# The diagonal mask of the selected attention branch: a product with the identity, or an addition on VectorE

## The chip, the core and the metric

The kernel runs on one core of one Trainium2 chip. A core has TensorE (matrix products and transposes, which write to PSUM), VectorE, ScalarE, GpSimd (POOL) and the DMA queues; each works through its own list of instructions in order, and the lists meet only at semaphores. The metric is the device time of one execution in microseconds (us), lower is better.

## What is computed

One layer of a hybrid decoder over 1024 positions: an input projection; sparse attention (8 heads of 64 in 2 groups) beside an mLSTM with 4 heads; an output projection; cross attention over 256 memory rows; a gated feed-forward part with a short convolution; a last normalisation. The change touches the sparse attention alone. Cut to what matters:

```python
s_s = einsum(qg, kg)                     # selected branch; with 16 of 16 blocks chosen: all keys up to the query
mask_s = tok <= tpos                     # causal
p_s = masked_softmax(s_s, mask_s);  o_s = einsum(p_s, vg)
mask_w = (kpos <= tpos) & (kpos > tpos - WINDOW) & (kpos >= 0)      # window branch, 512 keys
p_w = masked_softmax(s_w, mask_w);  o_w = einsum(p_w, vw)
p_c = masked_softmax(s_c, mask_c);  o_c = einsum(p_c, vc)           # compressed keys, 63 of them
o = gb[..., 0:1] * o_c + gb[..., 1:2] * o_s + gb[..., 2:3] * o_w
```

`SEL_TOPK` is 16 and there are 1024 / 64 = 16 blocks of keys, so each query's selected branch holds every block, and its mask is the causal one.

## The kernel before

**Jobs.** Queries go in blocks of 128. A job is one block of queries of one group: `JOB_BLOCKS` takes for group 0 the blocks 0, 7, 1, 6, 2, 5, 3, 4 and for group 1 the reverse way 4, 3, 5, 2, 6, 1, 7, 0. Each job has two parts: `br` 0, the selected branch, with all key blocks up to the diagonal (query block i has i + 1 of them, so 128 to 1024 columns), and `br` 1, the window branch with at most 5 key blocks and 64 compressed keys beside them. Each part has four heads (`GH`). That makes 16 x 2 x 4 = 128 heads of scores, 64 in each branch. "A job of the selected branch" means here the four heads of its first part.

**The way of one head.** TensorE (`score_head`) multiplies queries and keys in two products for each 512 columns (L1231, L1232; high and low part of the queries), then adds the mask: the identity `ident_r` times `mask_diag` (0 on and below the diagonal, -1e30 above) is accumulated on the last 128 columns of the scores (L1234). The window branch has a second mask at its old edge (`mask_edge`, also L1234) and the compressed keys (L1238 to L1240). VectorE (`shift_head`) waits for `head_scored` and takes the negated row maximum from PSUM (L2450; for compressed keys L2452). ScalarE (`exp_head`) writes exp(score - maximum) to SBUF and the row's sum beside it (L1776). VectorE inverts the sum (L2462), GpSimd scales the probabilities with it and the gate (L915, L919).

**The way of one block of keys.** When a branch's four heads are scaled, each block of 128 keys is turned: four transposes on TensorE (L1260), a rounded copy on ScalarE (`pt_hi`, L1796), the rest on VectorE (`pt_lo`, L2258), and two products with the values (L1281, L1282). At a job's end the sums are copied (L1804), turned back (L1251) and added into `o_nsa` (L1791, L2475).

**What sets the order.** The list `NSA_ORDER` is worked out before the program is built; all engines follow it. It puts a head's scores and up to three turned blocks by turns, with the turning at least `T_LAG` = 2560 columns of probabilities behind the scores. The scores of two heads fit in PSUM at a time (banks 0 to 3): `score_head(j)` waits for `head_exped` of head j - 2. Turned blocks have two banks (4, 5): `turn_block(k)` waits for `block_low` of block k - 2. The sums of a job use banks 6 and 7. While the first heads are scored, TensorE also does a late piece of the query projection (`fill_queries`, L1066 to L1070).

What stands behind the maximum on VectorE in the list is, by turns, the reciprocal of an earlier head and the `pt_lo` of the turned block. After the last block TensorE waits until `block_low` is complete, and VectorE goes on with the head norms of the attention. The masks are made once at the start by GpSimd (`masks_ready`).

Of the kernel before, what the change touches and what calls it, by code (L numbers as in the profile page):

```python
# [5 lines left out]
FP32 = mybir.dt.float32  # L6
FP32R = mybir.dt.float32r
ACT = mybir.ActivationFunctionType
ALU = mybir.AluOpType
# [3 lines left out]
P = 128  # L13
# [4 lines left out]
HALF = 512  # L18
# [49 lines left out]
def part_of(s):  # L68

    g, i = JOB_BLOCKS[s // 2]  # L70
    br = s % 2
    first = 0 if br == 0 else max(0, i - WT)
    return g, i, br, first, i + 1 - first
# [226 lines left out]
def build(nc, x_rows, mem, w_tiles, params, cmp_first, cmp_second, gate_bias, final_gain, out):  # L300
    ctx = ExitStack()
    with ctx:
# [5 lines left out]
        def at(name, offset, shape, dt=FP32):  # L308
            size = 4
            for s in shape[1:]:  # L310
                size *= s
            assert BASE + offset + size <= END, (name, BASE + offset + size - END)
            return nc.alloc_sbuf_tensor_at(name, shape, dt, offset=BASE + offset)
# [76 lines left out]
        mask_diag = at("mask_diag", o + 1536, [P, P], FP32R)  # L390
# [26 lines left out]
        c = FREE + 20 * KB + 32  # L417
# [617 lines left out]
        def _(pe):  # L1035
# [169 lines left out]
            def score_head(j):  # L1205

                s, hd = j // GH, j % GH
                job = s // 2
                g, i, br, first, blocks = part_of(s)
                if br == 0 and hd == 0:  # L1210
                    q_loaded[job % 2].add(4)
                    pe.wait_ge(q_loaded[job % 2].sem, q_loaded[job % 2].value())
                if j >= 2:
                    pe.wait_ge(head_exped.sem, j - 1)
                else:
                    pe.wait_ge(chunk_freed.sem, chunk_done.value(2 - 2 * j))
                if hd == 0 and job == 0:
                    pe.wait_ge(t('keys_ready').sem, 2 + 2 * br)
                n = blocks * P
                qa, qb = q_st[job % 2][:, 0, hd, :], q_st[job % 2][:, 1, hd, :]  # L1220
                bank = (FIRST_BANK + 2 * j) % 4
                for c in range(0, n, HALF):
                    m = min(HALF, n - c)
                    o = ps[:, bank + c // HALF, 0:m]
                    at_key = first * P + c
                    masks = []
                    if c <= n - P < c + HALF:
                        masks.append((n - P - c, mask_diag))
                    if br == 1 and i >= WT and c == 0:
                        masks.append((0, mask_edge))  # L1230
                    mm(o, qa, k_a[br][:, g, at_key:at_key + m], start=True, stop=False)  # L1231
                    last = mm(o, qb, k_a[br][:, g, at_key:at_key + m], start=False, stop=not masks)  # L1232
                    for z, (a, mask) in enumerate(masks):
                        last = mm(ps[:, bank + c // HALF, a:a + P], ident_r[:, :], mask[:, :],  # L1234
                                  start=False, stop=z == len(masks) - 1)
                if br == 1:
                    o = ps[:, bank + 1, P:P + DH]
                    mm(o, qa, kc_a[:, g, :], start=True, stop=False)  # L1238
                    mm(o, qb, kc_a[:, g, :], start=False, stop=False)
                    last = mm(o, ident_r[:, :], mask_cmp[:, i, :], start=False, stop=True)  # L1240
                last.then_inc(head_scored.sem, head_scored.up())
# [44 lines left out]
            for what, z in NSA_ORDER:  # L1286
                if what == "s":
                    score_head(z)
                    if z in FILL_AT:
                        c, k = FILL_AT[z]  # L1290
# [174 lines left out]
            for what, h, i in MEM_ORDER:  # L1465
# [11 lines left out]
                elif what == "f":  # L1477
                    z, c, k0, k1 = EARLY[i]
# [736 lines left out]
        def _(dve):  # L2215
# [16 lines left out]
            vector_chain, x_exp_ready, x_split = t("vector_chain"), t("x_exp_ready"), t("x_split")  # L2232
# [3 lines left out]
            tt, ts, stt = dve.tensor_tensor, dve.tensor_scalar, dve.scalar_tensor_tensor  # L2236
# [207 lines left out]
            def shift_head(j):  # L2444

                _, i, br, _, n = part_of(j // GH)
                n *= P
                flat = ps_flat[:, (FIRST_BANK + 2 * j) % 4 * HALF:((FIRST_BANK + 2 * j) % 4 + 2) * HALF]
                dve.wait_ge(head_scored.sem, j + 1)
                ins = dve.tensor_reduce(nsa_shift[:, j % 8, br:br + 1], flat[:, 0:n], AX.X, ALU.max, negate=True)  # L2450
                if br == 1:
                    ins = dve.tensor_reduce(nsa_shift[:, j % 8, 0:1], flat[:, 5 * P:5 * P + DH], AX.X, ALU.max,  # L2452
                                            negate=True)
                ins.then_inc(head_shifted.sem, head_shifted.up())
# [578 lines left out]
```

## Time and profile before

| what | value |
|---|---|
| time, median of 3 runs | 1747.2 us |
| the three runs | 1742.52, 1747.2, 1748.35 us |
| the profiled execution, first to last instruction | 1742.3 us |
| TensorE busy | 1682.1 us (97%) |
| TensorE weight loads | 1406.2 us (81%) |
| VectorE busy | 1229.0 us (71%) |
| ScalarE busy | 729.4 us (42%) |
| GpSimd busy | 881.1 us (51%) |
| attention scores and sums | 142 to 448 us |

The page gives the profiled execution's span and no other time of it; the lowest of the runs is 0.2 us above the span. PE is TensorE, PEld its weight loads, DVE VectorE, ACT ScalarE. Matmuls are pipelined and the end of a row is modelled: a row of 0.40 us may be followed by the next one's start 0.23 us later, so the distance from start to start tells more than the length. PEclk is TensorE's granted clock as a share of 2.4 GHz; its two levels are 1.00 and 0.50.

### The profile page before, as it was taken

What the parts mean: (1) busy time and instruction counts of PE and PEld (TensorE: products, weight loads), DVE (VectorE), ACT (ScalarE), POOL (GpSimd) and SP (SyncE); (2) the same over time, 40 slices, a digit from 0 to 9 for tenths busy, and PEclk for the clock granted to TensorE, in tenths of its full rate; (3) what the DMA queues carried; (4) which work ended last, traced back from release to release, by engine and by line L of the source; (5) the groups of instructions that cost most, each with busy time, mean ns of one, the idle gap of its engine ahead of it and who ended that gap; (6) DMA issues with size and microseconds to landing.
All of it is one profiled execution on the core that took longest, in us unless ns stands there. A gap on an engine that the chain in (4) does not pass through costs nothing.

```text
span 1742.3 us, 23240 instructions
## 1 busy us (share of the span) xinstructions
PE 1682.1 (97%) x8496; PEld 1406.2 (81%) x8496; DVE 1229.0 (71%) x1654; ACT 729.4 (42%) x1367; POOL 881.1 (51%) x671
## 2 busy tenths in 40 slices
PE   7998899998999999999999999999999999999997
PEld 6886788887788888889888787878888888877886
DVE  6764578776777877546554535878888878789965
ACT  5113577876233134115332314343444444443444
POOL 3342345443422421430412544379988788779841
PEclk9999899999999999999999999999999999999999
DMA  5230111110111113224201142234543454685332
GB/s 197 68 103 25 49 33 29 34 29 25 45 41 37 59 38 109 97 97 159 84 25 36 49 145 86 78 121 164 188 157 127 139 167 148 246 297 174 126 124 97
DMA packets 80334, 176.51 MB, mean 101 GB/s; under 512 B 7836, under 2 KB 24412, under 8 KB 80096
## 3 DMA queue, kind: packets, MB, share of 16 engines
q1 hardware_dynamic: 67944, 135.71, 23.5%
q10 hardware_dynamic: 12280, 39.34, 6.0%
q8 instruction: 68, 1.11, 0.3%
q14 instruction: 42, 0.34, 0.1%
HBM read 136.21 MB, written 38.81 MB: 100 GB/s over the span
## 4 chain that ended last, share of the span: by engine, by line
PE 56%; DVE 15%; POOL 12%; ACT 8%; issue 8%; DMA 1%; ACTq 0%; SPq 0%; POOLq 0%; DVEq 0%
PE ps L1066 13%; PE ps L1070 13%; PE ps L1069 13%; DVE x_t L2845 4%; PE ps L1260 3%; POOL sum_s L977 2%; ACT x_t L2086 2%; PE ps L1342 2%; POOL w_lo L971 2%; POOL w_lo L1027 2%; PE ps L1231 2%; PE ps L1281 2%; PE ps L1282 1%; DVE x_t L2874 1%; PE ps L1232 1%
## 5 line engine op out<-in xcount | busy, mean ns | idle before, releaser
L1066 PE MATMUL ps<-h_hi,w_hi 128*128 128x512 f32 x1060 | 418.3, 395 | 8.1 <-POOL h_lo L955 3.2
L1069 PE MATMUL ps<-h_lo,w_hi 128*128 128x512 f32 x1060 | 413.9, 390 | 0.0
L1070 PE MATMUL ps<-h_hi,w_lo 128*128 128x512 f32 x1060 | 413.8, 390 | 0.0
L882 POOL TENSOR_TENSOR w_hi<-w_raw,ones 128x1024 fp32r<-128x1024 f32 x52 | 109.3, 2101 | 516.3 <-PE ps L1066 433.5
L1066 PEld LDWEIGHTS ps<-h_hi,w_hi 128*128 128x128 f32 x1060 | 199.5, 188 | 57.4 <-ACT p_sum L2055 8.5
L1070 PEld LDWEIGHTS ps<-h_hi,w_lo 128*128 128x128 f32 x1060 | 199.5, 188 | 42.2
L1069 PEld LDWEIGHTS ps<-h_lo,w_hi 128*128 128x128 f32 x1060 | 199.6, 188 | 39.6
L915 POOL TENSOR_SCALAR probs<-probs,nsa_inv,gate_sig 128x640 f32<-128x640 f32 (+7 forms) x128 | 100.3, 783 | 178.6 <-DVE nsa_inv L2462 178.6
L2845 DVE SCALAR_TENSOR_TENSOR x_t<-ps,par,x_t 128x1023 f32<-128x1023 f32 x84 | 107.7, 1282 | 72.7 <-ACT x_t L2086 71.2
L2258 DVE TENSOR_TENSOR pt_lo<-ps,pt_hi 128x512 fp32r<-128x512 f32 (+1 forms) x148 | 101.7, 688 | 59.3 <-ACT pt_hi L1796 57.4
L887 POOL TENSOR_TENSOR w_lo<-w_raw,w_hi 128x1024 fp32r<-128x1024 f32 x52 | 139.6, 2685 | 4.0
L1796 ACT ACTIVATE pt_hi<-ps 128x512 fp32r<-128x512 f32 (+1 forms) x148 | 87.8, 596 | 51.7 <-PE ps L1260 51.0
L1260 PE MATMUL ps<-ident,probs 128*128 128x128 f32 (+1 forms) x592 | 97.7, 290 | 11.5 <-POOL probs L915 6.7
L1776 ACT ACTIVATE probs<-ps,nsa_shift 128x640 f32<-128x640 f32 (+7 forms) x128 | 89.7, 701 | 41.4 <-DVE nsa_shift L2450 22.6
L2450 DVE TENSOR_REDUCE nsa_shift<-ps 128x1 f32<-128x640 f32 (+7 forms) x128 | 88.9, 698 | 22.2 <-PE ps L1240 15.7
L1260 PEld LDWEIGHTS ps<-ident,probs 128*128 128x128 f32 (+1 forms) x592 | 66.4, 143 | 25.4 <-issue 11.1
L1231 PE MATMUL ps<-k_a,q_st 128*128 128x512 f32 (+3 forms) x192 | 70.2, 365 | 9.8 <-ACT probs L1776 5.3
L2258 DVE TENSOR_TENSOR z_lo<-h_part,z_hi 128x512 fp32r<-128x512 f32 x40 | 59.1, 1492 | 12.0 <-ACT z_hi L2133 12.0
L971 POOL TENSOR_TENSOR w_lo<-w_raw,w_hi 128x512 fp32r<-128x512 f32 x38 | 52.3, 1377 | 29.9 <-ACT w_hi L2073 29.9
L1281 PE MATMUL ps<-pt_hi,v_hl 128*128 128x512 f32 x132 | 65.3, 495 | 0.0
L1232 PE MATMUL ps<-k_a,q_st 128*128 128x512 f32 (+3 forms) x192 | 65.0, 345 | 0.0
L2686 DVE TENSOR_TENSOR x_t<-ps,x_t 128x1024 f32<-128x1024 f32 x16 | 19.5, 1222 | 64.0 <-PE ps L1070 63.9
(385 smaller groups left out, 4199.6 us busy)
## 6 DMA issues: line engine op xcount, KB each, us to landing
w_raw<-in_w_tiles SPq DMA_DIRECT2D x109, 512.0 KB, 3.4
w_raw<-in_w_tiles SPq DMA_DIRECT2D x55, 256.0 KB, 3.0
s_new<-in_w_tiles SPq DMA_DIRECT2D x44, 256.0 KB, 4.2
z_dram<-x_t ACTq DMA_DIRECT2D x21, 512.0 KB, 2.9
b<-z_dram SPq DMA_DIRECT2D x33, 256.0 KB, 3.8
q_st<-q_dram SPq DMA_DIRECT2D x64, 128.0 KB, 2.9
x_dram<-x_t ACTq DMA_DIRECT2D x14, 512.0 KB, 2.6
t_dram<-t_new ACTq DMA_DIRECT2D x22, 256.0 KB, 5.0
```

The lines of the kernel that those rows point to most:

```text
L882: pool.tensor_tensor(w_hi[s][:, :], w_raw[s][:, :], ones[:, :].to_broadcast([P, KT * P]), ALU.mult).then_inc(w_hi_made.sem, w_hi_made.up())
L887: pool.tensor_tensor(w_lo[s][:, :], w_raw[s][:, :], w_hi[s][:, :].bitcast(FP32), ALU.subtract).then_inc(weights_split.sem, weights_split.up())
L915: ins = pool.tensor_scalar(row, row, nsa_inv[:, j % 8, br:br + 1], gate_sig[:, i, 3 * h + 1 + br:3 * h + 2 + br], ALU.mult, ALU.mult)
L1066: ins = mm(out_ap, whi, x_hi, start=first, stop=False)
L1069: mm(out_ap, whi, x_lo, start=False, stop=False)
L1070: return mm(out_ap, wlo, x_hi, start=False, stop=last)
L1231: mm(o, qa, k_a[br][:, g, at_key:at_key + m], start=True, stop=False)
L1260: last = transpose(ps[0:width, 4 + k % 2, hd * P:hd * P + P], probs[:, at_p:at_p + width], ident[:, :])
L1281: mm(o, v, pt_hi[k % 3][0:e, :], start=br == 0 and a == 0, stop=False)
L1776: ins = f(probs[:, P_AT[j]:P_AT[j] + n], flat[:, 0:n], ACT.Exp, bias=nsa_shift[:, j % 8, br:br + 1], accum_out=nsa_sums[:, j % 8, br:br + 1])
L2258: return tt(out_lo, src, hi.bitcast(FP32), ALU.subtract)
L2845: ins = stt(fc[p][i][:, k:SEQ], ps_flat[:, b:b + SEQ - k], conv_f[:, FTAPS - 1 - k, n:n + 1], fc[p][i][:, k:SEQ], ALU.mult, ALU.add)
```

## The change

In the selected branch TensorE no longer adds the diagonal mask. VectorE adds it in PSUM, to the last 128 columns of the head's scores, ahead of the maximum, and waits for its own addition before it takes the maximum. The window branch keeps both of its masks on TensorE.

```diff
@@ score_head, TensorE
-                    if c <= n - P < c + HALF:
+                    if br == 1 and c <= n - P < c + HALF:
                         masks.append((n - P - c, mask_diag))
@@ shift_head, VectorE
                 dve.wait_ge(head_scored.sem, j + 1)
+                if br == 0:
+                    own = flat[:, n - P:n]
+                    tt(own, own, mask_diag[:, :].bitcast(FP32), ALU.add).then_inc(vector_chain.sem, vector_chain.up())
+                    dve.wait_ge(vector_chain.sem, vector_chain.value())
                 ins = dve.tensor_reduce(nsa_shift[:, j % 8, br:br + 1], flat[:, 0:n], AX.X, ALU.max, negate=True)
```

Lines behind the addition move down by four: L2450 of before is L2454 after, L2462 is L2466.

TensorE, group 1, query block 3 (four key blocks, the job from 312.6 us of the trace), two of its heads; `k_a_89` are the selected branch's keys, `q_st_93` the queries:

```order
@@ -1191,5 +1155,4 @@
 L1231 MATMUL ps<-k_a_89,q_st_93 128x512
 L1232 MATMUL ps<-k_a_89,q_st_93 128x512
-L1234 MATMUL ps<-mask_diag,ident_r 128x128
 L1260 MATMUL ps<-ident,probs 128x128 x4
 L1281 MATMUL ps<-pt_hi_96,vc_hl 128x512
@@ -1197,5 +1160,4 @@
 L1231 MATMUL ps<-k_a_89,q_st_93 128x512
 L1232 MATMUL ps<-k_a_89,q_st_93 128x512
-L1234 MATMUL ps<-mask_diag,ident_r 128x128
 L1260 MATMUL ps<-ident,probs 128x128 x4
 L1281 MATMUL ps<-pt_hi_94,v_hl 128x512
```

Of each head the product with `mask_diag` is gone; the transposes of the next block follow the scores directly.

VectorE in the same job, before; in brackets the semaphores that a row waits for:

```order
L2258 TENSOR_TENSOR pt_lo_98<-ps,pt_hi_95 128x512 [waits block_high]
L2450 TENSOR_REDUCE nsa_shift<-ps 128x1 [waits head_scored]
L2462 RECIPROCAL nsa_inv<-nsa_sums 128x1 [waits probs_scaled,head_exped]
L2258 TENSOR_TENSOR pt_lo_99<-ps,pt_hi_96 128x512 [waits block_high]
L2450 TENSOR_REDUCE nsa_shift<-ps 128x1 [waits head_scored]
L2462 RECIPROCAL nsa_inv<-nsa_sums 128x1 [waits probs_scaled,head_exped]
```

and after:

```order
L2258 TENSOR_TENSOR pt_lo_98<-ps,pt_hi_95 128x512 [waits block_high]
L2452 TENSOR_TENSOR ps<-ps,mask_diag 128x128 [waits head_scored]
L2454 TENSOR_REDUCE nsa_shift<-ps 128x1 [waits vector_chain]
L2466 RECIPROCAL nsa_inv<-nsa_sums 128x1 [waits probs_scaled,head_exped]
L2258 TENSOR_TENSOR pt_lo_99<-ps,pt_hi_96 128x512 [waits block_high]
L2452 TENSOR_TENSOR ps<-ps,mask_diag 128x128 [waits head_scored]
L2454 TENSOR_REDUCE nsa_shift<-ps 128x1 [waits vector_chain]
L2466 RECIPROCAL nsa_inv<-nsa_sums 128x1 [waits probs_scaled,head_exped]
```

Each head's wait for its scores has moved to the new addition, and the maximum waits for that addition; reciprocals and low parts keep their places, each one row further behind.

## Rows read from the trace of the kernel before

**Rows 1.** The page's first line: length of the profiled execution and its instructions.

```profile
span 1742.3 us, 23240 instructions
```

**Rows 2.** Busy time of the engines: middle of the attention stage, and whole.

```profile
core 0: us, PE busy (x) PEld busy (x) DVE busy (x) ACT busy (x) POOL busy (x), PEclk, DMA share, GB/s
229.00:381.00 152.00, 148.50 (x975) 127.05 (x975) 120.62 (x274) 119.65 (x315) 77.04 (x110) 1.00 0.10 30
...
sum 306.00, PE 281.90 PEld 235.41 DVE 209.47 ACT 209.51 POOL 128.34; mean PE 93.97 PEld 78.47 DVE 69.82 ACT 69.84 POOL 42.78
```

**Rows 3.** The chain of waits from 142 to 448 us, shares by line.

```profile
by line: PE ps L1260 19.7%; PE ps L1231 9.4%; PE ps L1281 9.3%; PE ps L1282 8.5%; issue 7.9%; PE ps L1232 7.9%; ACT pt_hi L1796 5.3%; DVE nsa_shift L2450 4.6%; ACT probs L1776 4.5%; DVE pt_lo L2258 2.9%; PE ps L1234 2.9%; PE ps L1251 2.1%; 
```

**Rows 4.** Who waited for whom, 142 to 448 us (us in total, times, longest).

```profile
ACT probs L1776 <- DVE nsa_shift L2450: 22.6, 26, 2.5
...
PEld ps L1231 <- ACT probs L1776: 9.7, 17, 1.8
```

**Rows 5.** TensorE in order of time: start us, us, engine, line, operation.

```profile
316.40 0.40 PE L1231 MATMUL ps<-k_a,q_st 128*128 128x512 f32 x1
...
316.87 0.23 PE L1234 MATMUL ps<-mask_diag,ident_r 128*128 128x128 f32 x1
316.93 0.60 PE L1260 MATMUL ps<-ident,probs 128*128 128x128 f32 x4
...
317.84 0.43 PE L1231 MATMUL ps<-k_a,q_st 128*128 128x512 f32 x1
```

**Rows 6.** VectorE in order of time, same step; in brackets idle time before.

```profile
315.96 0.68 DVE L2450 TENSOR_REDUCE nsa_shift<-ps 128x1 f32<-128x512 f32 x1
...
317.08 0.69 DVE L2258 TENSOR_TENSOR pt_lo<-ps,pt_hi 128x512 fp32r<-128x512 f32 x1 [0.37 <-ACT pt_hi L1796]
```

**Rows 7.** Line L2601: duration in ns, least, median and most.

```profile
L2601 DVE TENSOR_TENSOR tri<-ps,u_conv x32: 278/291/292, 494.8 to 682.8; 128x128 f32<-128x128 f32 x32
```

**Rows 8.** VectorE in order of time, three operations later in the program.

```profile
1297.73 0.69 DVE L2854 TENSOR_TENSOR ps<-ps,p_sum 128x512 f32<-128x512 f32 x1
1298.33 0.69 DVE L2856 TENSOR_TENSOR ps<-ps,v_sum 128x512 f32<-128x512 f32 x1
1299.05 1.23 DVE L2837 TENSOR_TENSOR ps<-ps,r_bc 128x1024 f32<-128x1024 f32 x1
```

**Rows 9.** Busy time in eleven jobs of the selected branch, same columns.

```profile
229.30:234.40 5.10, 4.14 (x30) 3.62 (x28) 4.26 (x12) 4.20 (x11) 2.53 (x5) 1.00 0.06 16
240.60:250.40 9.80, 9.80 (x65) 8.35 (x64) 7.68 (x15) 7.27 (x16) 6.05 (x7) 1.00 0.19 51
262.20:268.40 6.20, 5.85 (x36) 4.68 (x37) 5.70 (x15) 4.82 (x12) 3.40 (x5) 1.00 0.01 3
275.40:283.80 8.40, 8.40 (x56) 7.14 (x55) 6.76 (x15) 6.87 (x17) 4.25 (x7) 1.00 0.21 60
295.20:304.00 8.80, 8.71 (x57) 7.03 (x56) 6.96 (x16) 6.56 (x15) 4.75 (x6) 1.00 0.04 11
312.60:318.90 6.30, 6.16 (x38) 5.00 (x38) 5.42 (x13) 5.93 (x16) 3.18 (x6) 1.00 0.25 72
328.30:338.10 9.80, 9.54 (x62) 7.54 (x60) 7.72 (x16) 7.67 (x16) 4.10 (x5) 1.00 0.06 17
347.40:353.00 5.60, 4.47 (x30) 3.90 (x30) 4.44 (x12) 5.23 (x16) 3.24 (x5) 1.00 0.23 67
360.60:371.40 10.80, 10.65 (x68) 8.86 (x67) 8.88 (x17) 8.76 (x18) 4.57 (x6) 1.00 0.16 45
381.40:386.00 4.60, 3.42 (x24) 2.81 (x24) 3.34 (x12) 3.70 (x14) 2.57 (x5) 1.00 0.35 99
187.20:194.80 7.60, 5.97 (x25) 5.61 (x26) 3.41 (x11) 3.23 (x10) 2.89 (x5) 0.55 0.06 18
```

**Rows 10.** Chain in order of time, two maxima: start us, us, what.

```profile
142.11 0.30 DVE nsa_shift L2450
...
420.98 0.29 DVE nsa_shift L2450
```

## The prediction

> **What bounds the kernel now.** I read first the windows table of the attention stage, then the chain of waits there, then the waits, then TensorE and VectorE in order of time. The program is 1742.3 us long [rows 1], and the change touches the 306 us between 142 and 448 us. In them TensorE is busy 281.90 us, VectorE 209.47 and ScalarE 209.51 [rows 2]. The stage isn't even: from 229 to 381 us VectorE is busy 120.62 of 152 us, 79%, and ScalarE about as long. So the reader is to see three engines that are all near full, TensorE ahead. The chain of waits says the same: its largest lines are TensorE's (L1260, L1231, L1281, L1282, L1232), but VectorE's maximum L2450 holds 4.6%, 14.1 us, and the product with the masks, L1234, 2.9%, 8.9 us [rows 3]. ScalarE waits 22.6 us for L2450, and TensorE's next scores (weight load of L1231) 9.7 us for the exponentials behind it [rows 4]: only two heads of scores fit in PSUM. In order of time the middle looks like this: TensorE goes from product to product with no gap, one head and one block of keys in 1.43 us (L1231 at 316.40, the next at 317.84) [rows 5], while VectorE does a maximum, a reciprocal and a low part in that time and is idle for 0.37 us of the step [rows 6].
>
> **What is removed.** 64 of 160 mask products, one for each of the 64 heads of the selected branch (8 query blocks, 2 groups, 4 heads). A row's 0.23 us is mostly pipeline. What the queue gives back is the distance to the next start: L1234 at 316.87, L1260 at 316.93, 0.06 us [rows 5]. The chain agrees: 8.9 us over 160 products is 0.056 each [rows 3]. So 64 x 0.06 = 3.8 us of TensorE; a bound from above is the time of one whole row, 0.23 x 64 = 15, which the pipelining excludes here; the value taken is 3.8. It is worth this only where TensorE is what ends last.
>
> **What is added.** 64 additions over 128x128 on VectorE, PSUM and SBUF into PSUM, each with a wait of VectorE on its own result ahead of the maximum. The trace has no such addition, but it has neighbours: L2601, a tensor_tensor over 128x128 from PSUM and SBUF, takes 291 ns at the median, between 278 and 292 [rows 7]; writing to PSUM costs nothing more (0.69 us for 512 columns into PSUM at L2856, 0.69 into SBUF at L2258) [rows 6, 8]. The wait is seen in the same rows: L2856 starts 0.60 us after L2854, that is 0.09 ahead of its end, where nothing is awaited; L2837, which needs L2856's result, starts 0.72 us after it, 0.03 behind its end [rows 8]. So the addition takes the maximum's place and the maximum starts 0.29 + 0.03 = 0.32 us later: 64 x 0.32 = 20.5 us of VectorE. Bounds for one head: 0.19 (278 ns less the overlap of 0.09, if the wait cost nothing) and 0.40; I take 0.32, since the pair L2856, L2837 is the same pattern on the same memory.
>
> The trace puts 0.12 us on a dependent pair against an independent one. The Trainium skill (VectorE: DVE Perf Modes, section on the DRAIN) says that a semaphore between two VectorE operations costs nothing extra, as the next one waits for the pipe to empty anyway. By that rule the addition would cost 0.20 us and the 64 of them 12.8. The rows here contradict it, and the sum goes by the rows.
>
> **What is queued behind the new wait.** Behind the addition and its wait stand on VectorE the head's maximum, then a reciprocal (POOL waits for it, with slack of 2560 columns of probabilities, so it costs nothing) and the low part of a turned block (L2258). Behind the maximum stands ScalarE's exponential, and behind that TensorE's scores two heads on. Behind L2258 stands TensorE's next turn and the sum of the block. So the 0.32 us goes into both loops that feed TensorE.
>
> **Who pays, job by job.** One job of the selected branch (four heads) gets 1.28 us more of VectorE. Its idle time can't be filled wholly, as each step passes PE, ScalarE and VectorE in turn. The densest job shows how far: 5.70 busy of 6.20 us, 92%, at 262.2 us; I take 90% for a job pressed by VectorE alone. A job then lasts (busy + 1.28)/0.9 if that is more than now [rows 9]: 229.3 us: 6.16 for 5.1, +1.06; 240.6: +0.16; 262.2: 7.76 for 6.2, +1.56; 275.4: +0.53; 295.2: +0.36; 312.6: 7.44 for 6.3, +1.14; 328.3: +0.20; 347.4: +0.76; 360.6: +0.49; 381.4: +0.53. Sum 6.8 us. At 92% it would be 5.1, at 100% (only the jobs of two to four blocks are over) 1.8. The jobs that pay are the thin ones, where a head has few columns and the fixed part of each VectorE operation counts most. In these jobs the 0.06 us of TensorE is worth nothing, as VectorE ends last.
>
> The other six jobs (four before 229 us, two after 395) come out under 0.1 us each, as VectorE has room: the one from 187.2 us is busy 3.41 of 7.6 [rows 9]. In the six the maximum of the selected branch stands on the chain of waits 5 times, first at 142.11 and last at 420.98 us [rows 10]: 5 x 0.32 = +1.6. TensorE's saving there, 24 x 0.06 = 1.4, I count at 60%, since the five largest lines of TensorE's own hold 54.8% of the chain [rows 3] and smaller ones the rest: -0.9. Net +0.7.
>
> Sum: 6.8 + 0.7 = +7.5, rounded down to **+7 us**, as the branch with a window, which follows each job, has idle time on VectorE that takes up a piece. Behind 448 us everything starts when the last block is low, so the stage's delay goes whole into the end. The profiled execution has a span of 1742.3 us; the lowest of three runs is 1742.5, so what lies around the span is some 0.2 us, and the median, 1747.2, is 4.9 us above it: runs differ among themselves by 5.8 us. I add the difference to the median: 1747.2 + 7 = **1754 us**.
>
> **Rivals.** (1) *VectorE's work is hidden and TensorE's relief shows.* For it: in the jobs of six and seven blocks VectorE has about 2 us idle (240.6 and 360.6 us) [rows 9], more than 1.28; TensorE is busy 148.5 of 152 us in the middle [rows 2]. Against it: in the jobs from 229.3, 262.2 and 312.6 us only 0.84, 0.50 and 0.88 us are idle [rows 9], less than 1.28. It decides from the point where the low part waits for ScalarE anyway (0.37 us at 317.08 [rows 6]) longer than 0.32 in nearly each step. Then the stage gains up to 3.8 us: 1743 us. With part of it hidden, up to +2: 1749.
>
> The weight loads say something on this too: 235.41 us of 306 are weight load, 77%, against 68% for VectorE [rows 2]. The Trainium skill (Perfetto Trace Analysis, Identifying the Most-Contended Engine) would have TensorE judged by that share, and the most contended engine relieved first. By that rule the change goes the right way, and the result would be that of rival 1. In the stage as a whole the rows bear out TensorE as the first; in the thin jobs they don't (4.68 of weight load against 5.70 of VectorE at 262.2 us [rows 9]), which is why I give it less.
>
> (2) *The delay is latency, and all of it shows.* Every head's 0.32 us goes through the loop scores, maximum, exponential, scores two heads on: +20.5, less 3.8 of relief, +17: 1764 us; without the relief 1768. For it: ScalarE's 22.6 us of waiting for the maximum [rows 4]. Against it: that is 26 waits of 128 heads, and the chain takes the selected branch's maximum only 14 times of 64 (the first and the last stand in [rows 10]).
>
> (3) *The clock.* Where TensorE waits more, its granted clock could fall to the lower level (1.2 GHz of 2.4) in further stretches. The trace shows the price: the two-block job at 187.2 us, at a mean clock of 0.55, lasts 7.6 us, the like job at 381.4 us, at 1.00, lasts 4.6 [rows 9]: 3.0 us for one. Two more such stretches beside the forecast's +7: 1760 us. For it: that early job shows that the stage can fall to it. Against it: from 229 to 381 us, where most of the loss is forecast, the clock stands at 1.00 [rows 2].
>
> **Chances.** The forecast, VectorE ending last in the thin jobs (+2 to +12): 0.50. Rival 1 (-4 to +2): 0.25. Rival 2 (+12 to +21): 0.12. Rival 3: 0.13. What a measurement of this kernel can tell from no change is 0.3%, 5.2 us: 1742.0 to 1752.4. Faster than that is only the foot of rival 1 with the scatter of the runs: 0.05. Within: the rest of rival 1 and the lower third of the forecast: 0.37. Slower: 0.58. The range must take in rival 1 to nearly its end and rival 2 to its likeliest point, and leaves out a tenth on each side: 1744 to 1765 us; the forecast's own range is 1749 to 1759.
>
> **What would show it.** In the profile after: 64 additions of 0.28 to 0.30 us, and the maximum 0.03 us behind each; L1234 with 96 products left. The selected job of query block 3 (now 6.20 and 6.30 us) at 7.3 to 7.8; those of blocks 6 and 7 changed by less than 0.6. VectorE's busy time in the stage up by 18 to 21 us, its share in the thin jobs at 90% or more. On the chain L2450's share up and L1234's down to about 1.7%; the waits of ScalarE for the maximum up from 22.6, TensorE's weight loads waiting longer for L2258 and for the exponentials. The prediction is wrong in its sum if the thin jobs keep their length (rival 1), in its reach if the wide jobs get longer by over 1 us each (rival 2), and in its mechanism if the early and late parts of the stage carry the loss at a lower granted clock (rival 3).

## The result, and the profile after

The kernel after takes **1754.16 us** (median of 4 runs, 1753.23 to 1757.56), the kernel before 1745.53 us on the same chip (4 runs, 1742.52 to 1748.35). The ratio is 1.0057 with a 95% interval of 1.0045 to 1.007: slower by 9.9 us, between 8 and 12. (The ratio is estimated from all runs and isn't the quotient of the two medians, which differ by 8.6 us.) The forecast was 1754.0 us, 7 us above a starting point of 1747.2. That the two absolute numbers agree to 0.2 us is luck: by the medians the loss was 1.6 us larger than forecast (by the ratio 2.9), and the starting point was 1.7 us too high.

The page's first lines, after:

```profile
span 1752.8 us, 23176 instructions
...
PE 1678.4 (96%) x8432; PEld 1396.8 (80%) x8432; DVE 1242.8 (71%) x1718; ACT 729.7 (42%) x1367; POOL 882.1 (50%) x671
```

The span is 10.5 us longer than in [rows 1], with 64 products and their 64 weight loads fewer and 64 VectorE instructions more. The same run's time is 1754.51 us, so 1.7 us lie around the span; the prediction had put that at 0.2.

**Where the loss lies.** The addition of the last sum into `o_nsa` starts at 448.02 us before and at 458.77 after: 10.8 us later, and nothing behind it adds to that. To place it inside the stage I use a stretch that can be found in every kernel: from the first selected maximum of group 0's block 2 to the first one of group 1's block 7. It holds 40 of the 64 heads of the selected branch and the ten selected jobs that the forecast charged, and in all but two of the kernels below (e7 and e8, 0.99) its granted clock is 1.00. The stretch is read from one profile of each kernel; how much it varies between executions wasn't measured, so differences of a few tenths of a us in it carry no weight. Its ends, in VectorE's rows of after:

```profile
229.77 0.56 DVE L2454 TENSOR_REDUCE nsa_shift<-ps 128x1 f32<-128x384 f32 x1
...
403.51 1.22 DVE L2454 TENSOR_REDUCE nsa_shift<-ps 128x1 f32<-128x1024 f32 x1
```

The same stretch as a window, before:

```profile
229.30:395.50 166.20, 160.19 (x1052) 136.39 (x1051) 129.54 (x302) 129.80 (x350) 82.99 (x122) 1.00 0.11 31
```

and after, with the middle, five selected jobs (group 0 block 3, group 1 blocks 3, 5, 6, 7) and the whole stage (the last line sums three windows, 142 to 459 us); columns as in [rows 2]:

```profile
229.80:403.50 173.70, 160.22 (x1009) 131.53 (x1010) 138.84 (x340) 129.66 (x350) 82.48 (x121) 1.00 0.10 30
...
229.00:381.00 152.00, 141.66 (x892) 116.74 (x891) 123.73 (x297) 114.24 (x300) 73.27 (x104) 1.00 0.10 29
...
264.80:271.70 6.90, 5.64 (x34) 4.14 (x33) 6.28 (x16) 4.69 (x11) 3.04 (x5) 1.00 0.01 2
317.40:324.00 6.60, 6.38 (x37) 4.67 (x36) 6.08 (x15) 5.58 (x16) 3.18 (x5) 1.00 0.20 58
333.40:343.80 10.40, 9.49 (x57) 7.17 (x55) 8.40 (x16) 7.44 (x16) 4.00 (x5) 1.00 0.04 13
367.30:379.10 11.80, 10.94 (x66) 8.80 (x65) 9.56 (x19) 8.63 (x17) 4.30 (x5) 1.00 0.12 36
403.50:418.40 14.90, 12.02 (x60) 8.92 (x59) 10.42 (x19) 8.39 (x15) 4.51 (x5) 0.89 0.19 55
...
sum 317.00, PE 280.09 PEld 227.46 DVE 225.33 ACT 209.66 POOL 128.27; mean PE 93.36 PEld 75.82 DVE 75.11 ACT 69.89 POOL 42.76
```

The stretch grew by 7.6 us (166.15 to 173.74), and the part of the stage ahead of it by 0.45. The rest, 2.7 us, lies behind it. The reader should stop at two rows. The block-3 jobs were 6.2 and 6.3 us long in [rows 9] and are 6.9 and 6.6: longer, but far from the 7.8 and 7.4 of the forecast. The block-5 and block-6 jobs were 9.8 and 10.8 and are 10.4 and 11.8: the block-6 job has lost 1.0 us although VectorE is idle for 2.2 of its 11.8 us. TensorE's busy time in the stretch is the same as before, 160.2 us, in a stretch 7.6 us longer.

**The chain and the waits.** By-line shares of the chain from 142 to 448 us, after:

```profile
by line: issue 14.7%; PE ps L1260 13.9%; DVE nsa_shift L2454 8.3%; PE ps L1231 7.0%; ACT pt_hi L1796 6.9%; PE ps L1281 6.1%; DVE pt_lo L2258 5.8%; PE ps L1282 5.5%; PE ps L1232 5.3%; ACT probs L1776 5.3%; DVE ps L2452 2.1%; ACT probs L1779 
```

TensorE's five largest lines held 54.8% in [rows 3] and hold 37.8% now. The maximum went from 4.6% to 8.3%, the low part L2258 from 2.9% to 5.8%, the addition itself is 2.1%, and "issue" (time for which the chain names no instruction) went from 7.9% to 14.7%. The chain has moved from TensorE towards VectorE and ScalarE.

Who waits for whom, 142 to 458 us, after (us in total, times, longest):

```profile
ACT probs L1776 <- DVE nsa_shift L2454: 38.9, 44, 2.9
PEld ps L1260 <- DVE pt_lo L2258: 18.2, 28, 1.4
PEld ps L1231 <- ACT probs L1776: 18.2, 22, 2.2
...
PE ps L1231 <- ACT probs L1776: 11.1, 15, 1.8
...
PE ps L1260 <- DVE pt_lo L2258: 7.2, 12, 1.0
DVE ps L2452 <- PE ps L1232: 4.8, 5, 1.9
```

ScalarE's wait for the maximum was 22.6 us in 26 cases and TensorE's for the exponential 9.7 us in 17 [rows 4]. They are now 38.9 us in 44 cases and 18.2 us in 22. All 26 waits of before and all 44 of after belong to the 64 heads of the selected branch: a head of the window branch is released by the maximum of its compressed keys, a line of its own.

**One step of a wide job.** The additions, and four operations of VectorE in group 1's block 5 (start us, us):

```profile
L2452 DVE TENSOR_TENSOR ps<-ps,mask_diag x64: 270/289/300, 142.0 to 432.2; 128x128 f32<-128x128 f32 x64
```

```profile
338.46 0.28 DVE L2452 TENSOR_TENSOR ps<-ps,mask_diag 128x128 f32<-128x128 f32 x1
338.78 0.96 DVE L2454 TENSOR_REDUCE nsa_shift<-ps 128x1 f32<-128x768 f32 x1
339.65 0.68 DVE L2258 TENSOR_TENSOR pt_lo<-ps,pt_hi 128x512 fp32r<-128x512 f32 x1
340.25 0.29 DVE L2452 TENSOR_TENSOR ps<-ps,mask_diag 128x128 f32<-128x128 f32 x1
```

ScalarE and TensorE at the same place:

```profile
339.83 0.90 ACT L1776 ACTIVATE probs<-ps,nsa_shift 128x768 f32<-128x768 f32 x1 [1.51 <-DVE nsa_shift L2454]
```

```profile
340.39 0.66 PE L1260 MATMUL ps<-ident,probs 128*128 128x128 f32 x4 [0.66 <-DVE pt_lo L2258]
```

The maximum starts 0.04 us behind the addition's end. It ends at 339.74, and ScalarE, which starts at 339.83, has then stood for 1.51 us. Behind the maximum stands the low part, for which TensorE stands 0.66 us. The chain through this job says the same. Before (328 to 338 us):

```profile
by line: PE ps L1260 23.0%; PE ps L1281 15.9%; PE ps L1282 14.2%; PE ps L1231 12.5%; PE ps L1232 10.5%; ACT probs L1776 10.0%; DVE pt_lo L2258 7.0%; ACT pt_hi L1796 5.0%; PE ps L1234 1.8%; issue 1.6%; ACTq L1795 0.2%
```

The maximum isn't on it at all; TensorE ends last. And after (333 to 344 us):

```profile
by line: issue 32.5%; DVE nsa_shift L2454 17.5%; DVE pt_lo L2258 12.2%; ACT pt_hi L1796 11.5%; ACT probs L1776 6.9%; PE ps L1260 6.0%; ACT o_turn L1804 4.5%; PE ps L1281 3.9%; DVE ps L2452 3.8%; PE ps L1251 3.0%; DVE nsa_inv L2466 2.8%; PE 
```

Now the maximum has 17.5%, the low part 12.2%, and L1260 6.0%. Near a third is "issue", and most of that isn't idle time. One of its pieces:

```profile
339.99 0.65 issue
```

It lies inside ScalarE's exponential shown above, which runs from 339.83 to 340.73. The job has five such pieces, 3.1 of its 3.6 us of "issue": three beside a running exponential and two beside a running low part. So they belong to ScalarE and VectorE.

### The profile page after: what moved, and what is told of

The parts are those of the page before. It is cut to its first block, busy times and chain, and to the rows that moved or that the text cites. A ratio compares the mean times of both kernels' runs of the same rounds, so it can differ in the third digit from the quotient of the medians.

```text
span 1752.8 us, 23176 instructions
## 1 busy us (share of the span) xinstructions
PE 1678.4 (96%) x8432; PEld 1396.8 (80%) x8432; DVE 1242.8 (71%) x1718; ACT 729.7 (42%) x1367; POOL 882.1 (50%) x671
## 4 chain that ended last, share of the span: by engine, by line
PE 52%; DVE 17%; POOL 12%; issue 9%; ACT 9%; DMA 1%; SPq 1%; ACTq 0%; POOLq 0%; DVEq 0%
PE ps L1066 13%; PE ps L1070 13%; PE ps L1069 13%; DVE x_t L2849 4%; PE ps L1260 3%; POOL sum_s L977 2%; ACT x_t L2086 2%; POOL w_lo L971 2%; POOL w_lo L1027 2%; DVE x_t L2878 1%; DVE nsa_shift L2454 1%; PE ps L1342 1%; POOL spare_lo L1027 1%; POOL s_new L997 1%; PE ps L1231 1%
## 5 line engine op out<-in xcount | busy, mean ns | idle before, releaser
L2258 DVE TENSOR_TENSOR pt_lo<-ps,pt_hi 128x512 fp32r<-128x512 f32 (+1 forms) x148 | 101.5, 686 | 57.1 <-ACT pt_hi L1796 56.2
L1776 ACT ACTIVATE probs<-ps,nsa_shift 128x640 f32<-128x640 f32 (+7 forms) x128 | 89.9, 703 | 60.4 <-DVE nsa_shift L2454 38.9
L1260 PE MATMUL ps<-ident,probs 128*128 128x128 f32 (+1 forms) x592 | 98.0, 291 | 16.9 <-DVE pt_lo L2258 7.2
L2454 DVE TENSOR_REDUCE nsa_shift<-ps 128x1 f32<-128x640 f32 (+7 forms) x128 | 90.1, 704 | 16.7 <-PE ps L1240 14.4
L1260 PEld LDWEIGHTS ps<-ident,probs 128*128 128x128 f32 (+1 forms) x592 | 68.1, 142 | 34.4 <-DVE pt_lo L2258 18.2
L1231 PE MATMUL ps<-k_a,q_st 128*128 128x512 f32 (+3 forms) x192 | 70.2, 366 | 16.3 <-ACT probs L1776 11.1
L2258 DVE TENSOR_TENSOR z_lo<-h_part,z_hi 128x512 fp32r<-128x512 f32 x40 | 58.7, 1483 | 12.6 <-ACT z_hi L2133 12.6
L1231 PEld LDWEIGHTS ps<-k_a,q_st 128*128 128x128 f32 x192 | 37.1, 193 | 36.0 <-ACT probs L1776 18.2
```

What stands on the lines that cost most here:

```text
L1260: last = transpose(ps[0:width, 4 + k % 2, hd * P:hd * P + P], probs[:, at_p:at_p + width], ident[:, :])
L1776: ins = f(probs[:, P_AT[j]:P_AT[j] + n], flat[:, 0:n], ACT.Exp, bias=nsa_shift[:, j % 8, br:br + 1], accum_out=nsa_sums[:, j % 8, br:br + 1])
L2258: return tt(out_lo, src, hi.bitcast(FP32), ALU.subtract)
```

## Experiments

Two theories. **List**: the loss is the length of VectorE's list, 0.32 us per head, which shows where VectorE is full (the thin jobs of two to four key blocks); this is the forecast. **Latency**: the loss is the delay of the maximum within the loop scores, maximum, exponential, scores two heads on, whatever the job's width; this is rival 2's mechanism (rival 2 also has the whole of the delay show). Beside them stand the relief of TensorE (rival 1) and the clock (rival 3).

All results in one table: time against the kernel before on the same chip (the ratio again from all runs; it differs from the medians' by up to 0.0017), and from each profile the length of the stretch, VectorE's busy time in it, and ScalarE's waiting for the maximum of the main scores (142 to 458 us: us in total, times).

| kernel | median us | ratio (95%) | stretch us | VectorE busy | ScalarE waits |
|---|---|---|---|---|---|
| before | 1745.53 | 1 | 166.2 | 129.5 | 22.6, 26 |
| after | 1754.16 | 1.0057 (1.0045 to 1.007) | 173.7 | 138.8 | 38.9, 44 |
| e1_relief | 1742.53 | 0.9989 (0.9977 to 1.0002) | 165.4 | 129.3 | 20.0, 25 |
| e2_both | 1752.44 | 1.0064 (1.0042 to 1.0086) | 173.7 | 138.9 | 39.9, 45 |
| e3_thin | 1748.22 | 1.0029 (1.0017 to 1.0041) | 168.9 | 133.8 | 28.6, 34 |
| e4_wide | 1749.14 | 1.0039 (1.0024 to 1.0053) | 171.0 | 134.6 | 33.6, 37 |
| e5_front | 1752.21 | 1.0043 (1.0029 to 1.0057) | 172.9 | 138.6 | 33.0, 38 |
| e6_behind | 1744.96 | 1.0004 (0.9995 to 1.0013) | 168.2 | 137.0 | 24.8, 35 |
| e7_fused | 1749.02 | 1.0016 (1.0007 to 1.0026) | 169.3 | 130.4 | 26.0, 27 |
| e8_ring64 | 1745.78 | 1.0008 (0.9999 to 1.0018) | 169.0 | 129.9 | 24.0, 25 |
| e9_split | 1742.77 | 0.9992 (0.9983 to 1.0001) | 165.9 | 129.4 | 31.5, 34 |
| e10_double | 1774.36 | 1.0171 (1.0151 to 1.0191) | 183.8 | 149.9 | 56.0, 51 |

The kernel before had medians of 1744.2 us beside e1 to e4, 1744.57 beside e5 to e8, and 1744.15 beside e9 and e10.

### The two halves of the change, each alone

e1 takes the product away and adds nothing, so it leaves the selected branch unmasked; e2 adds on VectorE and keeps the product.

```diff
@@ e1_relief, against after
-                if br == 0:
+                if False:
                     own = flat[:, n - P:n]
@@ e2_both, against after
-                    if br == 1 and c <= n - P < c + HALF:
+                    if c <= n - P < c + HALF:
```

> Neither engine adds the diagonal mask in the selected branch (its scores are left unmasked): TensorE's relief alone, without VectorE's addition. By the forecast (the relief counts only where TensorE ends last, 64 x 0.06 = 3.8 us at most): 1 to 4 us under the kernel before, ratio 0.998 to 0.9995. If latency of the path scores, maximum, exponential is what the stage is made of, the relief also shortens it by 0.06 us per head on the path: the same size, so this run fixes what the relief is worth, not which theory holds.

> TensorE keeps its product with the mask in the selected branch and VectorE adds it as well (the mask counts twice, and the result is the same): the addition without the relief. If the relief in the changed kernel was worth nothing, since VectorE ends last: the time of the changed kernel, +8 to +10 us over before. If the relief still counted there: 1 to 4 us more than that, +10 to +14 us.

The stretch in e1 and in e2:

```profile
228.14:393.51 165.37, 157.92 (x1010) 131.78 (x1008) 129.28 (x301) 130.01 (x350) 83.45 (x122) 1.00 0.11 31
```

```profile
229.52:403.23 173.71, 162.70 (x1050) 135.95 (x1049) 138.88 (x340) 129.72 (x350) 82.66 (x121) 1.00 0.10 30
```

The relief alone is worth 0.8 us in the stretch and 1.7 us in the whole (by the medians), with an interval that includes zero. In e2 TensorE is busy 2.5 us longer than in after and the stretch is as long (173.71 and 173.74 us). So with the addition in place no relief shows there, and the addition is the whole loss; in the whole e2 is 8.2 us above before and after 8.6, by the medians.

### Thin jobs or wide jobs

e3 puts the addition only in jobs of up to four key blocks, e4 only in those of five and more; the others keep the product. Half of the stretch's 40 selected heads are thin.

```diff
@@ e3_thin, against after (score_head, shift_head)
-                    if br == 1 and c <= n - P < c + HALF:
+                    if (br == 1 or i >= 4) and c <= n - P < c + HALF:
-                if br == 0:
+                if br == 0 and n <= 4 * P:
@@ e4_wide, against after
-                    if br == 1 and c <= n - P < c + HALF:
+                    if (br == 1 or i < 4) and c <= n - P < c + HALF:
-                if br == 0:
+                if br == 0 and n > 4 * P:
```

> The addition on VectorE only in the jobs of one to four key blocks (32 of 64 heads); the wide jobs keep the product on TensorE. By my forecast the thin jobs carry the loss: +5 to +7 us. By the rival (latency in the wide jobs, as the profile of the changed kernel hints, where jobs of six to eight blocks grew by 0.7 to 2.2 us): +2 to +3 us.

> The addition on VectorE only in the jobs of five to eight key blocks (32 of 64 heads). By my forecast, in which wide jobs pay little: +1 to +2 us. By the rival, latency in the wide jobs: +6 to +7 us.

The stretch, thin and wide:

```profile
229.18:398.07 168.89, 159.82 (x1028) 133.77 (x1028) 133.81 (x319) 129.77 (x350) 82.65 (x121) 1.00 0.11 30
```

```profile
227.90:398.85 170.95, 160.50 (x1033) 134.18 (x1031) 134.62 (x323) 129.46 (x350) 82.88 (x122) 1.00 0.11 30
```

Thin: +2.7 us in the stretch. Wide: +4.8. Together 7.5, against the change's own 7.6, so the two parts add up. In the whole, by the medians, thin costs 4.0 and wide 4.9 us (5.1 and 6.8 by the ratios), so the medians of both lie between what the forecast and the rival had them do. The forecast had 5.1 for the thin jobs (1.06 + 1.56 + 1.14 + 0.76 + 0.53) and 1.7 for the wide ones. This is where it failed, and List fails with it: VectorE was busy 7.72 of 9.8 us in the block-5 job [rows 9], and the job still got longer.

### The same work ahead of the maximum or behind it

Both kernels keep the product and give VectorE one extra 128x128 addition per selected head, from two SBUF tiles into a spare one, on which nothing waits but the next of its kind. Only its place differs.

```diff
@@ e5_front, against before (shift_head)
                 dve.wait_ge(head_scored.sem, j + 1)
+                if br == 0:
+                    dve.wait_ge(vector_chain.sem, vector_chain.value())
+                    tt(spare[:, :], mask_diag[:, :].bitcast(FP32), mmask[:, :], ALU.add).then_inc(vector_chain.sem, vector_chain.up())
                 ins = dve.tensor_reduce(nsa_shift[:, j % 8, br:br + 1], flat[:, 0:n], AX.X, ALU.max, negate=True)
@@ e6_behind, against before
                 ins.then_inc(head_shifted.sem, head_shifted.up())
+                if br == 0:
+                    dve.wait_ge(vector_chain.sem, vector_chain.value())
+                    tt(spare[:, :], mask_diag[:, :].bitcast(FP32), mmask[:, :], ALU.add).then_inc(vector_chain.sem, vector_chain.up())
```

> TensorE keeps the product with the mask; in the selected branch VectorE does an addition of the same size over two SBUF tiles into a spare tile, ahead of the maximum, and waits for nothing of it. It stands in the maximum's way and in VectorE's list, but the wait for its result is gone (the 0.12 us that the trace of before put on a dependent pair). If the wait is a third of the cost: +6 to +8 us where the run with both masks gave +11. If position and length are all: as that run, +10 to +12, up to the length of the SBUF addition, which its profile will show.

> The same spare addition, but behind the maximum: ScalarE's exponential no longer waits for it, only VectorE's own list (reciprocal and low part behind it) is longer. If the loss is VectorE's list (the low part of the turned block comes late, TensorE's turn waits): nearly the same as the run ahead of the maximum, within 2 us. If it is the path scores, maximum, exponential, scores two heads on: less than half of it, +2 to +4 us.

The stretch, front and behind:

```profile
231.03:403.97 172.94, 161.87 (x1051) 135.91 (x1048) 138.56 (x342) 130.28 (x350) 83.80 (x121) 1.00 0.10 30
```

```profile
228.48:396.67 168.19, 160.82 (x1051) 136.26 (x1049) 136.98 (x342) 130.18 (x350) 83.11 (x122) 1.00 0.11 30
```

This pair decides between the two theories. VectorE does the same 342 instructions in both and is busy 9.0 and 7.4 us longer than before. Ahead of the maximum that costs 6.8 us, behind it 2.0. The whole times say the same from more runs: 7.6 us above before against 0.4 by the medians, with intervals far apart. The mean of the extra operation is 343 ns in front and 328 behind, 0.6 us over 40 heads at those means, so its length doesn't explain the 4.8 us between them. What does is who stands behind it: in front it delays the maximum and hence ScalarE; behind it delays only the reciprocal, the low part or a later maximum. ScalarE's waits in e5 and in e6:

```profile
ACT probs L1777 <- DVE nsa_shift L2454: 33.0, 38, 2.7
```

```profile
ACT probs L1777 <- DVE nsa_shift L2451: 24.8, 35, 2.5
```

e5 also bears on the price of the new wait. Two VectorE rows of e5, in the block-3 job of group 1:

```profile
318.30 0.28 DVE L2453 TENSOR_TENSOR spare<-mask_diag,mmask 128x128 f32<-128x128 f32 x1
318.50 0.68 DVE L2454 TENSOR_REDUCE nsa_shift<-ps 128x1 f32<-128x512 f32 x1
```

Without a wait between them the maximum starts 0.20 us after the addition starts, in after 0.32 (338.46, 338.78). Yet after is only 0.8 us longer in the stretch than e5, where 40 x 0.12 would be 4.8. Some of e5's spare additions took much longer than their 281 ns (up to 1.52 us), so over the stretch's 40 heads the distances from addition to maximum sum to 11.0 us in e5 and to 12.9 in after, and only 1.9 us lie between them. What the wait costs the kernel isn't separated cleanly.

### A fused pass, with its control

e7 does mask and maximum in one VectorE pass for jobs of up to six blocks, against a bf16 row of zeros with the mask at its end. The row needs 1.5 KB of SBUF, taken from the probabilities (64 in place of 66 x 128 columns); e8 is the kernel before with that smaller buffer.

```diff
@@ e7_fused, against after (shift_head; exp_head takes scale -1 for these)
-                if br == 0:
-                    own = flat[:, n - P:n]
-                    tt(own, own, mask_diag[:, :].bitcast(FP32), ALU.add).then_inc(vector_chain.sem, vector_chain.up())
-                    dve.wait_ge(vector_chain.sem, vector_chain.value())
-                ins = dve.tensor_reduce(nsa_shift[:, j % 8, br:br + 1], flat[:, 0:n], AX.X, ALU.max, negate=True)
+                if br == 0 and n <= 6 * P:
+                    ins = dve.tensor_tensor_reduce(
+                        out=flat[:, 0:n], in0=flat[:, 0:n], in1=mask_row[:, 6 * P - n:], scale=-1.0, scalar=3e38,
+                        op0=ALU.add, op1=ALU.min, accum_out=nsa_shift[:, j % 8, br:br + 1])
+                else:
+                    ins = dve.tensor_reduce(nsa_shift[:, j % 8, br:br + 1], flat[:, 0:n], AX.X, ALU.max, negate=True)
@@ e8_ring64, against before
-P_COLS = 66 * P
+P_COLS = 64 * P
```

> For jobs of one to six key blocks (48 heads) the mask is added within the pass that takes the extreme (one tensor_tensor_reduce, add and minimum, scale -1, the exponential with scale -1), so VectorE has no instruction more and no wait; jobs of seven and eight blocks keep the product; the ring of probabilities is 64 blocks in place of 66 to make room for the mask row. If the loss is VectorE's extra instruction: no loss against the kernel with the shorter ring and the product, and TensorE's relief of 48 x 0.06 = 2.9 us at most: -2 to 0 us against that kernel. If the fused pass is slower for each column than a plain reduction, the loss comes back in the wide jobs: +3 us or more.

> The kernel before with a ring of 64 blocks for the probabilities in place of 66: the control for the fused kernel. The order list shifts a little; no theory here needs it to change the time: within 2 us of before.

VectorE's groups by shape in e7 (busy us, mean ns):

```profile
L2459 DVE TENSOR_REDUCE nsa_shift<-ps 128x1 f32<-128x640 f32 x32 | 26.0, 813 | 7.3 <-PE ps L1243 7.3
...
L2455 DVE DVE_READ_ACCUMULATOR2_ANT nsa_shift<- 128x1 f32 x48 | 6.8, 141 | 0.0
L2455 DVE CUSTOM_DVE_ANT_0 ps<-ps,mask_f 128x640 f32<-128x640 f32 x8 | 6.6, 820 | 0.0
```

The fused pass over 640 columns takes 820 ns and a plain maximum 813. The read of its result, 141 ns, begins before the pass has ended:

```profile
298.65 0.82 DVE L2455 CUSTOM_DVE_ANT_0 ps<-ps,mask_f 128x640 f32<-128x640 f32 x1
299.39 0.14 DVE L2455 DVE_READ_ACCUMULATOR2_ANT nsa_shift<- 128x1 f32 x1
```

The result is there 0.88 us behind the start, 0.07 later than a plain maximum's, where the separate addition makes it 0.32 later. The stretch in e7 and in e8:

```profile
229.27:398.58 169.31, 160.24 (x1015) 132.86 (x1013) 130.44 (x337) 130.14 (x350) 83.40 (x122) 0.99 0.11 30
```

```profile
228.81:397.79 168.98, 161.89 (x1051) 136.93 (x1049) 129.94 (x301) 129.86 (x350) 82.95 (x122) 0.99 0.11 30
```

The stretch is 169.3 us against 169.0 of the control: the mask is on VectorE in all but four of the stretch's 40 heads (query block 6 of group 1 keeps the product), and the loss is gone there. In the whole time e7 is 3.2 us above e8, more than was expected, with intervals that overlap (1.0007 to 1.0026, 0.9999 to 1.0018). Its last sum starts 1.1 us behind e8's (451.97 against 450.84 us); what lengthens the rest, where the two have the same instructions, isn't known. So the fused form avoids most of the loss, but no gain on the kernel before is shown.

### A shorter way to the exponential, and a longer one

e9 is the kernel before, where in the window branch with up to four key blocks the main maximum is reported before that of the compressed keys is taken. e10 adds the mask twice.

```diff
@@ e9_split, against before (shift_head; exp_head waits for small_shifted ahead of the compressed keys)
+                early = br == 1 and n <= HALF
+                if early:
+                    ins.then_inc(head_shifted.sem, head_shifted.up())
                 if br == 1:
                     ins = dve.tensor_reduce(nsa_shift[:, j % 8, 0:1], flat[:, 5 * P:5 * P + DH], AX.X, ALU.max,
                                             negate=True)
-                ins.then_inc(head_shifted.sem, head_shifted.up())
+                done = t("small_shifted") if early else head_shifted
+                ins.then_inc(done.sem, done.up())
@@ e10_double, against after
                     dve.wait_ge(vector_chain.sem, vector_chain.value())
+                    tt(own, own, mask_diag[:, :].bitcast(FP32), ALU.add).then_inc(vector_chain.sem, vector_chain.up())
+                    dve.wait_ge(vector_chain.sem, vector_chain.value())
```

> The kernel before, with VectorE's step ahead of the exponential made shorter in another place: in the window branch of jobs with up to four key blocks (32 heads) the maximum of the main scores is reported before the maximum of the compressed keys is taken (0.13 us each, 4.2 us in all), so ScalarE may begin earlier; nothing is computed less. If the path maximum, exponential, scores two heads on carries the loss of the changed kernel (some 60% of what is put on it shows): 1 to 3 us faster than before. If only the length of VectorE's list counted: no change, as the list is the same.

> The changed kernel with the mask added twice on VectorE, each addition waited for (the result is the same). One addition costs +10 us in all. If it is latency on a path with some slack used up by the first: the second costs at least as much, +12 to +16 more, so +22 to +26 over before. If the cost of the first was a one-time fit of the order and VectorE still had room: +5 to +9 more.

(ScalarE's 31.5 us in e9's line of the table take in waits that stood at the compressed keys' maximum before.) e9 shortens the stretch by 0.3 us and the whole by 1.4 (medians), with an interval that includes zero: a better version isn't shown. e10's stretch, and its waits for the maximum (142 to 458 us):

```profile
230.90:414.71 183.81, 162.22 (x1010) 131.84 (x1011) 149.89 (x381) 130.18 (x351) 82.33 (x120) 1.00 0.10 28
```

```profile
ACT probs L1776 <- DVE nsa_shift L2456: 56.0, 51, 3.1
```

Were all of it to show, each addition would cost 40 x 0.32 = 12.8 us in the stretch. The first costs 7.6, 59% of that, the second 10.1, 79%. The price per head rises with what is already there, which fits a path whose slack the first addition has in part used up. In the whole e10 is 30.2 us above before by the medians, more than the 22 to 26 expected; in its profile the last sum starts at 473.67 us, 25.7 later than before's and 14.9 later than after's.

## Why the prediction held in its total, and where it failed

The total held because errors cancelled. Inside the stretch the jobs were to cost 6.8 us and cost 7.6, but that sum is made of thin jobs charged too much by 2.4 us and wide jobs charged too little by 3.1; the outer jobs were charged 2.5 us too little.

**What is added: right.** The additions take 289 ns at the median (270 to 300), forecast 291, and the maximum starts 0.03 to 0.04 us behind their end: 0.32 us per head. L2601 gave the length, and the pair L2856, L2837 the wait.

The Trainium skill (VectorE: DVE Perf Modes, "The DRAIN you can't avoid") has a semaphore between two VectorE operations cost nothing extra, from a comparison of eight copies with and without. The traces here don't agree: 0.32 us from start to start with the wait, 0.20 at the median without it in e5, for operations of nearly the same length (289 and 281 ns). They agree with another sentence of that section, which the prediction left out: a next operation that isn't held back starts earlier.

**What is removed: little, as forecast.** In the stretch the forecast gave the relief nothing, and with the addition in place nothing shows (173.74 against 173.71 us); even alone it is 0.8 there. The 0.9 us credited to the six outer jobs can't be told from the clock: e2, which keeps the product, ends the stage 3.0 us earlier than after. The share of the chain was divided by all 160 products, but only 107 pieces of the chain are mask products, 0.083 us each; the 0.06 us of a product is better seen in e2, where 40 products keep TensorE busy for 2.5 us.

By the share of weight loads the Trainium skill (Perfetto Trace Analysis, Identifying the Most-Contended Engine) would have had TensorE relieved first. e1 shows what that was worth: 1.7 us of at most 3.8 in the whole, with an interval that includes zero, against 9.9 us for the change with the work put on VectorE.

**Who pays: this step failed.** The forecast took a job's length as (busy + 1.28)/0.9, so that only jobs in which VectorE was already full would pay. It misses both ways. The thin jobs cost 2.7 us for 5.1: the block-3 job of group 1 is busy 6.08 of 6.6 us now, 92%, as its gaps shrank (the 0.37 us of [rows 6] is 0.22 now); and from a job's first maximum on only three of its four additions stand, as the first one delays the part ahead of it. The wide jobs cost 4.8 us for 1.7. Their 20% of idle VectorE time isn't slack; the reading that fits is that in it VectorE waits for its turn in a loop. What the forecast called "busy" and "idle" is an average over a job; what decides is whether the operation delayed is the one that the next engine stands waiting for, and ScalarE stood waiting for the maximum of 26 of the 64 selected heads before the change. e5 and e6 show this with the work held the same.

**Rival 2 had the mechanism, not the size.** It let every head's 0.32 us show, 12.8 us in the stretch; 7.6 show. The prediction's first argument against it misread a row: the 26 waits were set against 128 heads, but all of them belong to the 64 selected ones, 41%. The second, that the maximum was seldom on the chain before, looked at one chain: in the block-5 job the maximum was not on it at all, and 0.32 us per head was enough to bring it there at 17.5%. Being off the chain says nothing about how far off.

**The outer jobs.** Forecast +0.7 us, measured +3.2: +0.5 ahead of the stretch and +2.7 behind it. Of these some 1.6 us are the clock: the block-7 job of group 1 lasted 14.89 us at a granted clock of 0.89 in after, and 13.33 us at 1.00 in e2, which has the same additions there:

```profile
403.23:416.56 13.33, 10.60 (x63) 8.04 (x62) 10.42 (x19) 8.38 (x15) 4.52 (x5) 1.00 0.21 61
```

From the stretch's end to the last sum before lasts 52.55 us at a clock of 0.94, after 55.26 at 0.91, and e2 52.55 at 0.97: with the additions there and a higher clock nothing is lost behind the stretch.

**Rival 3** is thus a small term and not the cause: over 142 to 229 us the clock is 0.88 after against 0.86 before, in the stretch it is 1.00 in both.

**Rival 1** is false: VectorE's addition isn't hidden.

**The signs.** 96 products of L1234 were left, as forecast (64 with `mask_diag`), and by the pieces of the chain from 142 to 448 us they hold 5.7 us, 1.9%, for 1.7 forecast; the maximum's share, ScalarE's waits and both of TensorE's went up as foretold. The block-3 jobs (6.9, 6.6 us) missed their 7.3 to 7.8. From the start of the first maximum to the end of the last, the block-6 jobs grew by 1.0 us each, not by less than 0.6, and the block-7 jobs by 0.1 (group 0) and 2.6 (group 1, of it 1.6 the clock). Over 1 us each was to mark the forecast's reach as wrong in rival 2's direction: these lengths come to its edge, and e4 settles it. VectorE's busy time in the stage rose by 15.9 us (209.47 to 225.33), not by 18 to 21: the additions' rows sum to 64 x 0.288 = 18.4 us, and time that two operations overlap is counted once.

**The starting point.** The prediction added its +7 to the median of three runs, 1747.2 us; the fourth run brought the median to 1745.53. From there the sum would have been 1752.5.

**Still open.** How the wide jobs' 4.8 us divides between the loop through the exponential and the one through the low part isn't measured; e6's 2.0 us, where the exponential isn't delayed, bounds the second for thin and wide jobs together. Nor is the cost of the wait by itself. Why the block-7 job of group 0 hardly grew is open too.

## What to carry to other kernels

Where, as here, three engines pass work round in a loop with only two buffers, a gap in one engine's row need not be spare time: price an added operation by who waits for the operation behind it, not by the engine's busy share in the job. The same 0.3 us operation cost three times as much in the stretch ahead of the result that the next engine waits for as behind it. Before moving work off the engine that looks full, run the relief alone: here it was worth less than 2 us.

## What the hardware showed that wasn't expected

- An addition and a minimum in one VectorE pass (`tensor_tensor_reduce`) took as long as a plain maximum over the same columns: 820 against 813 ns for 640 columns, 686 for 512 either way. Its result comes with a second instruction of 141 ns.
- An addition from two SBUF tiles over 128x128 took 281 ns at the median and up to 1.52 us (e5), 0.77 (e6); the one with PSUM as a source stayed between 270 and 300 ns in all 64 cases. All 29 of the 128 SBUF additions that took over 300 ns ran beside an operation of GpSimd, against 33 of the other 99; of the 64 with PSUM, 39 did, and none was stretched. No run tests GpSimd as the cause. The longest one, and GpSimd beside it:

```profile
247.74 1.52 DVE L2453 TENSOR_TENSOR spare<-mask_diag,mmask 128x128 f32<-128x128 f32 x1
```

```profile
247.22 1.90 POOL L883 TENSOR_TENSOR w_hi<-w_raw,ones 128x1024 fp32r<-128x1024 f32 x1
```

- Shrinking the buffer of probabilities by 256 of 8448 columns made the stretch 2.8 us longer (e8), all of it in the jobs behind 360 us. This isn't the hardware: `NSA_ORDER` is worked out from the buffer's size, and its first difference is the second head of the job from 360.65 us, which now stands behind three more turned blocks. In the whole e8 is 1.2 us above before, with an interval that includes zero.
